# Hybrid encoder trunk with 32 experts per layer: the up weights get a queue on ScalarE

### Which function is being tuned?

```python
for l in range(DEPTH):                      # DEPTH = 2
    h = rms_norm(x, attn_norm_w[l])
    proj = h @ w_in[l]                      # three token mixers use its columns
    ...
    x = x + jnp.concatenate([y_a, y_b, y_c], axis=-1) @ w_out[l]
    h = rms_norm(x, ffn_norm_w[l])
    # hierarchical MoE: best of 4 groups, top 2 of its 8 experts -> weights[token, expert]
    hg = jnp.einsum('td,edf->tef', t, w_gate[sl])      # w_gate, w_up: 32 x 1024 x 512
    hu = jnp.einsum('td,edf->tef', t, w_up[sl])
    act = jax.nn.silu(hg) * hu * weights[:, sl, None]
    out = out + jnp.einsum('tef,efd->td', act, w_down[sl])   # w_down: 32 x 512 x 1024
    ...
return rms_norm(x, final_norm_w)
```

### What does the change do?

For the up chunks whose slot was held by an expert's gate, up, back or down of the same layer (up 4 to up 30 of each layer, 54 chunks, all of which take a slot that a down held), ScalarE issues the load on its own queue. It does so right after its copy of the down product of expert e-4, which waits for that product, so no further wait is added. SyncE skips these chunks, with their waits. `load` and `wait_freed` are moved out of SyncE's block and take the queue as an argument.

```diff
+        def load(queue, li, part, n):
+            slot, signal, _ = chunk(li, part, n)
+            to = ring[:, slot, :]
...
+            elif part in ("gate", "up"):
+                src = (w_gate if part == "gate" else w_up)[li, n, :, :].rearrange("(p k) f -> p (k f)", k=KC)
...
+            queue.dma_start(to, src).then_inc(signal, 16)
+
+        def wait_freed(queue, li, holder):
...
+                queue.wait_ge(M["down_mm" if part == "down" else "hidden_mm"], li * NE + n + 1)
+
+        BEHIND = {}
+        for c in ALL:
+            holder = HELD_BY[c]
+            if c[1] == "up" and holder is not None and holder[0] == c[0] and holder[1] in ("gate", "up", "back", "down"):
+                BEHIND.setdefault((c[0], holder[1] == "down", holder[2]), []).append(c)
+        BY_ACT = {c for chunks in BEHIND.values() for c in chunks}
...
             for li in range(DEPTH):
                 for i, (part, n) in enumerate(WEIGHTS):
-                    if HELD_BY[li, part, n] is not None:
-                        wait_freed(li, HELD_BY[li, part, n])
-                    if li == 0 and i == 0:
-                        load_params(0)
-                    load(li, part, n)
+                    if (li, part, n) not in BY_ACT:
+                        if HELD_BY[li, part, n] is not None:
+                            wait_freed(sp_, li, HELD_BY[li, part, n])
+                        if li == 0 and i == 0:
+                            load_params(0)
+                        load(sp_, li, part, n)
...
                     act_tanh(M, li, e, n)
+                    for c in BEHIND.get((li, False, e), ()):
+                        load(act, *c)
                     if e == 0:
                         places_copy(M, PwT[0], n)
                     y_copy(M, ysb, n)
+                    for c in BEHIND.get((li, True, e), ()):
+                        load(act, *c)
                     if e + 1 < NE:
                         places_copy(M, PwT[(e + 1) % 2], n + 1)
```

More of the change, by code:

```diff
@@ L423, in extra_passes @@
             return eng.value_load(more[0:1, e:e + 1], min_val=0, max_val=MORE)
+        def load(queue, li, part, n):
+            slot, signal, _ = chunk(li, part, n)
+            to = ring[:, slot, :]
+            if part == "in":
+                to = to[:, 0:KC * IN_WIDTH[n]].rearrange("p (k n) -> p k n", k=KC)
+                for c0, w in W_IN_PIECES[n][1:]:
+                    queue.dma_start(to[:, :, IN_WIDTH[n] - w:], w_in[li, :, c0:c0 + w].rearrange("(k p) n -> p k n", p=P)
+                                  ).then_inc(signal, 16)
+                c0, w = W_IN_PIECES[n][0]
+                to, src = to[:, :, 0:w], w_in[li, :, c0:c0 + w].rearrange("(k p) n -> p k n", p=P)
+                if n == 0:
+                    queue.dma_start(to[:, 0:HALF, :], src[:, 0:HALF, :]).then_inc(head_landed, 16)
+                    to, src = to[:, HALF:, :], src[:, HALF:, :]
+            elif part == "out":
+                to = to.rearrange("p (c n) -> p c n", c=OUT_ROWS)
+                src = w_out[li, n * OUT_ROWS * P:(n + 1) * OUT_ROWS * P, :].rearrange("(c p) n -> p c n", p=P)
+            elif part == "down":
+                src = w_down[li, n, :, :].rearrange("(p c) d -> p (c d)", c=FC)
+                if n == NE - 1:
+                    half = FC // 2 * D
+                    queue.dma_start(to[:, 0:half], src[:, 0:half]).then_inc(last_down_half, 16)
+                    to, src = to[:, half:], src[:, half:]
+            elif part in ("gate", "up"):
+                src = (w_gate if part == "gate" else w_up)[li, n, :, :].rearrange("(p k) f -> p (k f)", k=KC)
+            else:
+                k0 = HALF * FF * (part == "back")
+                for h, w in enumerate((w_gate, w_up)):
+                    src = w[li, n, :, :].rearrange("(p k) f -> p (k f)", k=KC)[:, k0:k0 + HALF * FF]
+                    queue.dma_start(to[:, h * HALF * FF:(h + 1) * HALF * FF], src).then_inc(signal, 16)
+                return
+            queue.dma_start(to, src).then_inc(signal, 16)
@@ new lines, in wait_freed @@
+        def wait_freed(queue, li, holder):
+            if holder[0] == "late":
+                step = LATE_FREED_BY[holder[1]]
+                queue.wait_ge(done["pe"], nth(li, "pe", step))
+                if step[0] == "y":
+                    queue.wait_ge(done["dve"], nth(li, "dve", step))
+                elif step[0] == "lg":
+                    queue.wait_ge(done["dve"], nth(li, "dve", ("rs2",)))
+                return
+            li, part, n = holder
+            if part in ("in", "out"):
+                step = FREED_BY[n if part == "in" else len(W_IN_PIECES) + n]
+                queue.wait_ge(done["pe"], nth(li, "pe", step))
+            elif part == "front":
+                queue.wait_ge(M["front_mm"], len(EDGES) * li + EDGES.index(n) + 1)
+            else:
+                queue.wait_ge(M["down_mm" if part == "down" else "hidden_mm"], li * NE + n + 1)
@@ L432, in _ @@
             sp_.dma_start(x[:, :, :], x_v).then_inc(x_loaded, 16)
[L434 to L483, removed]
```

### What did one profiled run look like?

One profiled execution on the slowest core, in us unless ns is written; L12 is line 12 of the kernel. 1 busy time (PEld: TensorE's weight loads), 2 busy tenths in 40 slices (PEclk: granted clock), 3 DMA queues, 4 the chain that ended last, 5 costly groups with the idle time before them and its releaser, 6 DMA issues.

```text
span 1183.3 us, 26463 instructions
## 1 busy us (share of the span) xinstructions
PE 923.9 (78%) x11004; PEld 587.3 (50%) x11004; DVE 354.0 (30%) x1165; ACT 202.8 (17%) x600; POOL 8.1 (1%) x24
## 2 busy tenths in 40 slices
PE   7999889667678786986699988996666666765954
PEld 6877745333344443553388777453333333433532
DVE  4666343111112232231166645321111111111213
ACT  2275211000001010110124652110000000000001
POOL 2000000000000000000000000000000000000000
PEclk9999989887889998998899999898888888888977
DMA  9853489999999999999996326899999999999995
GB/s 340 319 223 143 151 337 428 429 429 430 429 428 428 429 429 428 412 427 431 405 399 257 124 99 252 353 429 428 430 431 427 431 430 428 431 429 428 428 427 208
DMA packets 50633, 436.17 MB, mean 369 GB/s; under 512 B 9408, under 2 KB 13760, under 8 KB 24640
## 3 DMA queue, kind: packets, MB, share of 16 engines
q1 hardware_dynamic: 50496, 434.26, 88.0%
HBM read 433.20 MB, written 1.05 MB: 367 GB/s over the span
## 4 chain that ended last, share of the span: by engine, by line
PE 46%; DMA 39%; DVE 4%; issue 4%; SPq 2%; DVEq 2%; ACT 1%; ACTq 0%
DMA ring<-in_w_up 38%; PE ps L623 13%; PE ps L711 8%; PE ps L639 5%; PE ps L855 5%; PE ps L648 3%; PE ps L591 3%; PE ps L727 2%; PE ps L611 2%; SPq L462 1%; PE ps L716 1%; DMA ring<-in_w_in 1%; SPq L464 1%; PE ps L824 1%; PE ps L774 1%
## 5 line engine op out<-in xcount | busy, mean ns | idle before, releaser
L623 PE MATMUL ps<-ring,xg 128*32 128x256 f32 x4352 | 314.2, 452 | 173.9 <-DMA ring<-in_w_up 168.6
L623 PEld LDWEIGHTS ps<-ring,xg 128*32 128x32 f32 x4352 | 170.0, 129 | 301.4 <-issue 239.9
L1204 DVE SCALAR_TENSOR_TENSOR th<-th,ps 128x128 f32<-128x128 f32 x72 | 20.7, 287 | 588.1 <-ACT th L977 588.1
L639 PE MATMUL ps<-ring,actT 128*32 128x256 f32 x2304 | 139.2, 382 | 14.1 <-issue 13.2
L977 ACT ACTIVATE th<-ps 128x128 f32<-128x128 f32 x72 | 20.0, 277 | 510.2 <-PE ps L623 474.2
L639 PEld LDWEIGHTS ps<-ring,actT 128*32 128x32 f32 x2304 | 69.0, 109 | 75.3 <-DVE actT L1208 22.6
L591 PE MATMUL ps<-xh,Pb 128*32 128x256 f32 x1152 | 79.5, 394 | 23.4 <-issue 19.4
L711 PE MATMUL ps<-hT,ring 128*128 128x256 f32 x416 | 93.5, 382 | 1.0 <-ACT hT L1014 0.8
L711 PEld LDWEIGHTS ps<-hT,ring 128*128 128x128 f32 x416 | 77.8, 190 | 15.0 <-issue 4.4
L648 PE MATMUL ps<-ysb,PwT 32*128 32x256 f32 x992 | 71.6, 403 | 0.0
L981 ACT ACTIVATE ysb<-ps 128x256 f32<-128x256 f32 x64 | 24.5, 383 | 223.9 <-PE ps L639 223.9
(11 more groups left out here) (259 smaller groups left out, 681.5 us busy)
## 6 DMA issues: line engine op xcount, KB each, us to landing
ring<-in_w_down SPq DMA_DIRECT2D x62, 2048.0 KB, 40.4
ring<-in_w_gate SPq DMA_DIRECT2D x60, 2048.0 KB, 45.2
ring<-in_w_up SPq DMA_DIRECT2D x60, 2048.0 KB, 46.9
ring<-in_w_in SPq DMA_DIRECT2D x6, 2048.0 KB, 15.5
ring<-in_w_out SPq DMA_DIRECT2D x4, 2048.0 KB, 18.6
ring<-in_w_gate SPq DMA_DIRECT2D x8, 1024.0 KB, 29.3
ring<-in_w_up SPq DMA_DIRECT2D x8, 1024.0 KB, 31.3
ring<-in_w_in SPq DMA_DIRECT2D x6, 1024.0 KB, 16.0
```

Of the source, the lines that this page charges most:

```text
L623: last = mm(b_gate[j * SLOTS:(j + 1) * SLOTS, 0:2 * GQ], tokens[:, k, :], ring[:, low:high + 1:high - low, o:o + GQ], start=(k == 0), stop ...
L639: last = mm(b_y[j * SLOTS:(j + 1) * SLOTS, 0:DQ], actT[:, c * SLOTS:(c + 1) * SLOTS], ring[:, slot, o:o + DQ], start=(c == 0), stop=(c == ...
```

### What were the times without the change?

| | before |
|---|---|
| median of 3 runs | 1184.43 us (1184.11 to 1186.07) |
| the profiled execution | 1185.0 us, span 1183.3 us |
| TensorE busy | 923.9 us (78%) |
| ScalarE busy | 202.8 us (17%) |
| mean granted clock of TensorE | 0.906 of full speed |
| HBM read | 433.20 MB, 367 GB/s over the span |
| q1, the queue of SyncE | 434.26 MB, 88.0% of the 16 DMA engines' span |
| chain that ended last | PE 46%, DMA 39% (ring<-in_w_up 38%) |

### What did the forecast say?

The prediction took the DMA engines to bound the kernel while the experts run, at 429 GB/s. It added 12 us of lateness behind layer 0's idle stretch to 1184.4 us, giving 1196.5 us, range 1184 to 1201.

### Did it help?

New time over old: 1.0079, so slower.

The changed kernel takes 1194.78 us (median of 4 runs, 1194.43 to 1196.2), beside 1184.59 us for the kernel before: 10.2 us more. The ratio on record is 1.0079 (95% interval 1.0066 to 1.0091). Dividing the two medians gives 1.0086; the recorded ratios further down also differ from those of their medians, by up to 0.0013. The profiled execution has a span of 1193.3 us at a mean granted clock of 0.902; the engines' busy times hardly moved (TensorE 929.2 us, ScalarE 205.2 us).

The account below looks back on a forecast made before the run.

Parts of the forecast that it names:

- the main mechanism: While the experts run, ups on a second queue land up to three experts early, and gates and downs pay for it.
- The change removes no wait that matters: On SyncE and ScalarE: no byte or wait that matters goes; each up is issued at most about a microsecond later.
- Two queues share the engines evenly: At the DMA engines: an up needs about 9.7 us, instead of 46.9 us from issue to landing behind some eight chunks.
- TensorE runs 12 us later in the steady stretch: In the steady stretch of experts: 3e+4.5 chunks delivered when gate(e) lands, where 3e+2 sufficed; 2.5 x 4.9 = 12 us later.
- The idle stretch at 480 us: Layer 0, expert pass at 482.76 us, all 11 slots full: DMA idle time grows from 1.2 us to about 13 us.
- Everything behind it moves by 12: After the idle stretch in layer 0, all that follows comes 12 us later.
- Layer 1 adds under 1 us: Layer 1 meets one expert with an extra pass near its end, with slots to spare: under 1 us.
- The rival, that two queues close gaps between transfers: Transfers served in issue order; 1% on some 550 us of saturated DMA gives 1179 us; chance of faster 0.12.

### Why was the prediction right, and which of its terms were off?

The prediction said 1196.5 us (its sum, 1184.4 + 12, gives 1196.4) and the kernel took 1194.78 us against 1184.59 before (ratio 1.0079, 1.0066 to 1.0091). Slower was right, and so was the main mechanism; three sizes were off, one wait was left out, and the idle time lay in more places than forecast.

**The main cause.** The second queue lets the up weights overtake gates and downs. TensorE then comes about 13 us late to the run of experts in layer 0 with over 32 tokens, which take extra passes and free their slots late. The ring of 11 slots is full and its queued loads have landed before TensorE frees the next slot, and the DMA engines, which bound this kernel, idle: they moved 365 GB/s instead of 423 between 420 and 510 us of layer 0, which is 12.2 us more idle time. With the extra passes left out in both kernels (tokens beyond the first 32 of an expert are not computed) the difference shrank from 10.2 us to 1.2 us (1182.38 against 1181.17 us, intervals overlapping). With one queue on SyncE and only the order of the loads changed, the same stretch ran at 366 GB/s and the same passes started within 0.2 us of the changed kernel's. With gates, ups and downs all on ScalarE in the old order, up to the critical stretch of layer 0, the time was that of the kernel before (ratio 1.0003, 0.9993 to 1.0013).

**The change removes no wait that matters, and ScalarE issues at most a microsecond later than SyncE did.** Right. SyncE's waits for the hidden product came after the down product anyway, and 65 loads issued by ScalarE in the old order cost nothing measurable. An up of the changed kernel is issued at 451.00 us, 0.1 us after the end of the down product that frees its slot.

**Two queues share the engines evenly, so an up needs about 9.7 us.** The share was right, the time was not: 14.9 us in the median. At the start of layer 0 five ups were issued 7.76 us apart, and their times to landing were 14.9, 16.8, 19.5, 21.4 and 23.4 us. They grow by (23.4 - 14.9) / 4 = 2.1 us each, so one up is served in 7.76 + 2.1 = 9.9 us, twice the 4.9 us that a 2 MB chunk takes alone at 429 GB/s. The first of them still took 5 us more than its service. The Trainium skill, in "DMA: Bandwidth & Descriptors", section "Queues, rings and completion order", says that each DMA engine takes turns among the queue rows it has work for; by that rule two busy queues get half each, and the 9.9 us agree. What the extra 5 us are, no run separates.

**TensorE runs 12 us later in the steady stretch, as 2.5 chunks more are delivered before each hidden product can start.** Mis-sized both ways. The hidden products started only 9.4 and 10.0 us later, about two chunks of 4.9 us. With one queue and an order in which two chunks more come ahead of each hidden product, they started 9.7 and 10.1 us later, which fits; that the ups land later than assumed would explain it, but no run isolates that. And gates were not the only late ones: the down product now waited for its weights too (31 waits, 64.3 us in all), a wait left out of the sum. The last down product ahead of the first extra pass started 12.8 us later, and the lag was 13.2 us at that pass and 13.7 us at the last of the passes that belong to experts with extra passes there.

**The idle stretch at 480 us, 1.2 us before, grows to about 13 us.** The size was right within a microsecond: 12.2 us more. The place was half right. The ring was full before the last expert with extra passes (249 GB/s from 490 to 510 us), but also at the experts before it (360 GB/s from 420 to 450 us).

**Everything behind it moves by 12.** This was the term that put the total 2 us too high. The first half of expert 31 in layer 0 started 10.6 us later, layer 1's first expert 9.7 us, and the last half expert of layer 1 again 9.7 us. So some 2 us are given back at the end of layer 0 and at the boundary. About half of it shows in the rate: 411 GB/s from 565 to 610 us against 400 GB/s from 555 to 600 us before, worth 1.2 us; the rest was not isolated. That the total came out so close is in part luck: the lag was 1.7 us larger than forecast and what is given back was not forecast at all, and the two work against each other.

**Layer 1 adds under 1 us.** Right. With the change in layer 1 alone, the kernel took 1184.55 us against 1185.19 (ratio 0.9993, 0.998 to 1.0007), though the ups overtook there too and the extra pass near the end started 11.2 us later.

**The rival, that two queues close gaps between transfers,** is out: the rate from 240 to 400 us is 429 GB/s with one queue and with two. This agrees with the Trainium skill, which says in "DMA: Bandwidth & Descriptors", section "Issuing engines are not separate DMA queues", that starting transfers from several engines saves only the time to issue them.

### What carries over to other kernels?

Here, with transfers as the bound, a second queue added no bandwidth (429 GB/s with one and with two), but it changed who was served first: the loads with a queue of their own got an equal turn, though they were a third of the experts' bytes and arrived two experts before they were wanted. Ask which load the compute engine waits for after the change, and how much slack the buffers then have where the compute engine becomes the slower side; here a lag of some 10 us was free through all of layer 1 and cost 10 us in the one stretch of layer 0 where the ring was nearly full already. Before loads are moved to an engine that also computes, look in the trace at how long such issues hold the engine, and with how much queued. An up held ScalarE for 0.33 us on a queue of ups alone, but for up to 7.07 us where ScalarE issued gates, ups and downs on one queue; a piece of the input projection held it for 23.48 us. What such a hold costs depends on what stands behind it: the 7.07 us cost nothing measurable.

### What did the runs show that was not expected?

- An up issued to an idle second queue beside a busy one took 14.9 us to land though its service takes 9.9 us, and between 400 and 470 us, where the DMA engines were idle at times, still at least 14.7 us. SyncE had issued a down and a gate some 3.5 us ahead of each; whether that is the reason was not tested.
- The issue of a load can hold its engine for long. With many loads in flight, ScalarE was held for 4.2 us by half-size gate and up loads and for 23.48 us by a piece of the input projection; on SyncE, in the kernel before, the same kinds took 4.2 and up to 12.18 us. On SyncE no compute engine waits behind such an issue; with all loads into slots freed by experts issued by ScalarE it stood ahead of ScalarE's copies, layer 1 started 20.3 us later, and the kernel took 1204.32 us against 1186.3.
- TensorE's granted clock does not explain the loss: in the stretch where the time is lost, 420 to 510 us of layer 0, it was 0.96 before and after the change. Without extra passes its mean was even lower (0.88 against 0.906 before), and the kernels were 4 to 5 us faster.
